# Scores of a dilated attention stage taken over a head's own 64 rows, two groups at once

### Which function is being tuned?

```python
q = (h @ w_q).reshape(bsz, seq, B_GROUPS, B_HEADS, B_HEAD_DIM)
q = _rms(q, q_gain[:, None, :]) * (B_HEAD_DIM ** -0.5)
...
        for g, (window, dil) in enumerate(zip(B_WINDOWS, B_DILATIONS)):
...
            s = jnp.einsum('birhd,bjrhd->bhrij', qb, kb).astype(f32) + biases[g][None, :, None]
...
            s = jnp.where(valid[None, None], s, -jnp.inf)
            lse = jax.nn.logsumexp(s, axis=-1)
            p = jnp.exp(s - lse[..., None]).astype(vb.dtype)
            o = jnp.einsum('bhrij,bjrhd->birhd', p, vb).reshape(bsz, B_BLOCK, B_HEADS, B_HEAD_DIM)
...
        wts = jax.nn.softmax(jnp.stack(lses), axis=0)
        o = jnp.einsum('gbqh,gbqhd->bqhd', wts, jnp.stack(outs))
```

### Which lines change?

The query tile keeps one copy, with both heads on their own halves. A score product takes the 64 rows of its head alone, placed at row 0 or 64 of TensorE. In the weights of group 1 the two heads of each pair change places (on the host, in the layout of the weights for queries and keys), so that group 0 and group 1 of a head lie on opposite halves. Scores of each group go to a PSUM bank of their own. Clearing the tile and the wait for it fall away.

```diff
@@ -479,7 +480,7 @@
 
     region = ExitStack()
     dl_t = sb("dl_t", [P, 2, 2 * T], F32, region)
-    dl_q = sb("dl_q", [P, GROUPS, 2, 2 * T], F32, region)
+    dl_q = sb("dl_q", [P, GROUPS, 2 * T], F32, region)
     dl_k = sb("dl_k", [P, 2, GROUPS, 2 * T], F32, region)
     dl_v = sb("dl_v", [P, 2, GROUPS, T // P, 4 * HD], F32, region)
     dl_bias = sb("dl_bias", [P, 2, GROUPS, T], F32, region)
@@ -537,6 +538,16 @@
         return ap[:, at0:at0 + GROUPS * keys].rearrange("p (g k) -> p g k", g=GROUPS)
 
     dl_ps = ps[:, DL_BANK:DL_BANK + 3, :].rearrange("p b n -> p (b n)")[:, 0:3 * GROUPS * P]
+
+    def dl_scores(keys):
+
+        at0 = 0 if keys == T else T
+        return ps[:, DL_BANK:DL_BANK + GROUPS, at0:at0 + keys]
+
+    def dl_rows(a, g):
+
+        odd = (a + (g == SWAPPED)) % 2
+        return slice(HD * odd, HD * (odd + 1))
 
 
     region = ExitStack()
@@ -980,10 +991,13 @@
                     if hd > 1 or a > 1:
                         pe.wait_ge(dl_PTd, hd if a == 0 else hd - 1)
                     first = T * (a // 2)
-                    for tile, keys in ((1, T), (0, P)):
-                        for g in range(GROUPS):
-                            mm = nc.tensor.matmul(dl_blocks(dl_ps, keys)[:, g, :], dl_q[:, g, a % 2, first + P * tile:first + P * (tile + 1)],
-                                                  dl_k[:, u % 2, g, first:first + keys], start=True, stop=True)
+                    for groups in ((0, SWAPPED), (2,)):
+                        for tile, keys in ((1, T), (0, P)):
+                            for g in groups:
+                                rows = dl_rows(a, g)
+                                mm = nc.tensor.matmul(dl_scores(keys)[:, g, :], dl_q[rows, g, first + P * tile:first + P * (tile + 1)],
+                                                      dl_k[rows, u % 2, g, first:first + keys], start=True, stop=True,
+                                                      tile_position=(rows.start, 0))
                     mm.then_inc(dl_scored, 1)
 
             pe.wait_ge(xk_ready, k_before[ek] + KC)
@@ -1850,10 +1864,8 @@
                     if j % 2 == 0:
                         if u:
                             dve.wait_ge(dl_scored, 4 * u)
-                        for odd in range(2):
-                            rows = slice(HD * odd, HD * (odd + 1))
-                            op = nc.vector.scalar_tensor_tensor(dl_q[rows, g, odd, :], dl_t[rows, slot % 2, :], q_gain[rows, g:g + 1],
-                                                                dl_rr[rows, :], ALU.mult, ALU.mult)
+                        op = nc.vector.scalar_tensor_tensor(dl_q[:, g, :], dl_t[:, slot % 2, :], q_gain[:, g:g + 1],
+                                                            dl_rr[:, :], ALU.mult, ALU.mult)
                     else:
                         if u > 1:
                             dve.wait_ge(dl_scored, 4 * (u - 1))
@@ -1879,14 +1891,13 @@
                         dve.wait_ge(dl_turned, hd - 1)
                     S = dl_S[:, hd % 2, :]
                     for tile, keys in ((1, T), (0, P)):
-                        nc.vector.tensor_tensor_reduce(dl_blocks(S, keys), dl_blocks(dl_ps, keys), dl_bias[:, hd % 2, :, T - keys:T],
+                        nc.vector.tensor_tensor_reduce(dl_blocks(S, keys), dl_scores(keys), dl_bias[:, hd % 2, :, T - keys:T],
                                                        1.0, -3.0e38, ALU.add, ALU.max, dl_max[:, hd % 2, tile:tile + 1]).then_inc(dl_biased, 1)
                     dve.wait_ge(dl_biased, 2 * hd + 2)
                     nc.vector.tensor_scalar(dl_nmax[:, hd % 2, :], dl_max[:, hd % 2, :], -1.0, None, ALU.mult).then_inc(dl_neg, 1)
 
             nc.vector.tensor_scalar(q_gain[:, :], aux[:, HG_NORM + 1 + GROUPS:HG_NORM + 1 + 2 * GROUPS], HD ** -0.5, None, ALU.mult).then_inc(q_gain_ready, 1)
             dve.wait_ge(q_gain_ready, 1)
-            dve.wait_ge(dl_zero, 1)
             stage_norm("dil", lambda: split_low(*ahead_of(st, 0, 0), (0,)))
             norm_columns(1, ek)
             for t in range(DL_TICKS):
@@ -2165,7 +2176,6 @@
 
         def dil():
             st = stages["dil"]
-            nc.gpsimd.memset(dl_q[:, :, :, :], 0.0).then_inc(dl_zero, 1)
             for point in range(2 * DL_TICKS):
                 t, half = divmod(point, 2)
                 for hd in dl_due(point, DL_SCALE):
@@ -2234,12 +2244,23 @@
 ]
 
 
+def swapped_heads(w):
+
+    w = np.array(w)
+    at0 = SWAPPED * HEADS * HD
+    group = w[..., at0:at0 + HEADS * HD]
+    w[..., at0:at0 + HEADS * HD] = group.reshape(*group.shape[:-1], HEADS // 2, 2, HD)[..., ::-1, :].reshape(group.shape)
+    return w
+
+
 def kernel(**inputs):
     import concourse.bacc as bacc
     from concourse.bass_utils import run_bass_kernel_spmd
 
     nc = bacc.Bacc("TRN2", target_bir_lowering=False, num_devices=1)
     arrays = {name: np.ascontiguousarray(inputs[name]) for name in INPUTS}
+    for name in ("b_w_q", "w_kv"):
+        arrays[name] = swapped_heads(arrays[name])
     arrays["consts"] = constants()
     io = {name: nc.dram_tensor(f"in_{name}", a.shape, F32, kind="ExternalInput").ap() for name, a in arrays.items()}
     io["out"] = nc.dram_tensor("out", (1, T, D), F32, kind="ExternalOutput").ap()
```

More of the change, by code:

```diff
@@ L46 @@
 QKV = GROUPS * HEADS * HD
+SWAPPED = 1
 A_HEADS = 8
@@ L499, in build_program @@
         sem(n) for n in ("dl_scored", "dl_biased", "dl_neg", "dl_exp", "dl_rd", "dl_sc0", "dl_sc1")]
-    dl_turned, dl_PTd, dl_pv, dl_ohi, dl_zero = [sem(n) for n in ("dl_turned", "dl_PTd", "dl_pv", "dl_ohi", "dl_zero")]
+    dl_turned, dl_PTd, dl_pv, dl_ohi = [sem(n) for n in ("dl_turned", "dl_PTd", "dl_pv", "dl_ohi")]
     DL_UNIT = 3 * GROUPS
```

### Where does the old version spend its time?

One profiled execution on the slowest core, in us unless ns is written; L12 is line 12 of the kernel. 1 busy time (PEld: TensorE's weight loads), 2 busy tenths in 40 slices (PEclk: granted clock), 3 DMA queues, 4 the chain that ended last, 5 costly groups with the idle time before them and its releaser, 6 DMA issues.

```text
span 2250.1 us, 39099 instructions
## 1 busy us (share of the span) xinstructions
PE 2195.8 (98%) x13971; PEld 1964.5 (87%) x13971; DVE 1650.3 (73%) x1920; ACT 1246.0 (55%) x1666; POOL 716.0 (32%) x547
## 2 busy tenths in 40 slices
PE   8999998999999999999999999999999999998998
PEld 6888998888888899899888888999888888887887
DVE  7876887887787667666887787644887688686873
ACT  5654654665665444454665466454665466445662
POOL 3431662442342211211343243200342244222432
PEclk9999999999999999999999999999999999999999
DMA  6665743665566544444466566544566566533662
GB/s 202 195 205 185 240 157 96 185 202 183 183 188 210 168 151 148 143 147 149 150 194 210 162 190 212 161 137 135 163 192 200 165 193 203 170 105 115 193 212 96
DMA packets 371155, 387.89 MB, mean 172 GB/s; under 512 B 11334, under 2 KB 366031, under 8 KB 371056
## 3 DMA queue, kind: packets, MB, share of 16 engines
q1 hardware_dynamic: 357104, 369.14, 52.7%
q10 hardware_dynamic: 13952, 17.41, 2.4%
HBM read 376.02 MB, written 10.49 MB: 172 GB/s over the span
## 4 chain that ended last, share of the span: by engine, by line
PE 84%; DVE 7%; issue 3%; ACT 2%; POOL 2%; ACTq 0%; DMA 0%; POOLq 0%; DVEq 0%
PE ps L789 42%; PE ps L790 22%; PE ps L743 3%; PE ps L745 3%; PE ps L744 3%; DVE wlo L1584 2%; DVE xg L1602 1%; PE ps L946 1%; PE ps L833 1%; PE ps L900 1%; PE ps L835 1%; PE ps L834 1%; PE ps L764 1%; PE ps L766 1%; PE ps L765 1%
## 5 line engine op out<-in xcount | busy, mean ns | idle before, releaser
L789 PE MATMUL ps<-xg,whi 128*128 128x512 f32 x2816 | 986.7, 395 | 10.2 <-DVE xg L1602 6.5
L1584 DVE TENSOR_TENSOR wlo<-raw,whi 128x1024 fp32r<-128x1024 f32 (+2 forms) x652 | 901.0, 1397 | 124.9 <-ACT whi L1213 124.8
L1213 ACT ACTIVATE whi<-raw 128x1024 fp32r<-128x1024 f32 (+2 forms) x652 | 720.9, 1114 | 229.8 <-PE ps L790 146.5
L790 PE MATMUL ps<-xg,wlo 128*128 128x256 f32 x2816 | 786.8, 279 | 0.0
L789 PEld LDWEIGHTS ps<-xg,whi 128*128 128x128 f32 x2816 | 528.5, 188 | 136.7 <-issue 8.3
L790 PEld LDWEIGHTS ps<-xg,wlo 128*128 128x128 f32 x2816 | 531.9, 189 | 0.2
L789 PE MATMUL ps<-hT,whi 128*128 128x512 f32 x1408 | 488.5, 392 | 0.0
L790 PE MATMUL ps<-hT,wlo 128*128 128x256 f32 x1408 | 393.5, 280 | 0.0
L789 PEld LDWEIGHTS ps<-hT,whi 128*128 128x128 f32 x1408 | 264.2, 188 | 58.4
L2113 POOL TENSOR_TENSOR gate_r<-gate,r 128x512 f32<-128x512 f32 x88 | 189.5, 2153 | 296.2 <-DVE gate L1662 296.2
L790 PEld LDWEIGHTS ps<-hT,wlo 128*128 128x128 f32 x1408 | 264.4, 188 | 0.0
(11 more groups left out here) (254 smaller groups left out, 3094.2 us busy)
## 6 DMA issues: line engine op xcount, KB each, us to landing
raw<-in_ffn_w_in SPq DMA_DIRECT2D x352, 512.0 KB, 3.5
raw<-in_ffn_w_out SPq DMA_DIRECT2D x64, 768.0 KB, 5.0
raw<-in_ffn_w_out SPq DMA_DIRECT2D x64, 640.0 KB, 5.0
raw<-in_w_kv SPq DMA_DIRECT2D x48, 512.0 KB, 4.3
raw<-in_a_w_in SPq DMA_DIRECT2D x32, 512.0 KB, 4.5
raw<-in_b_w_q SPq DMA_DIRECT2D x24, 512.0 KB, 3.9
raw<-in_sb_w_qkv SPq DMA_DIRECT2D x24, 512.0 KB, 4.2
bias_by_distance<-bias_rows ACTq DMA_DIRECT2D x12, 768.0 KB, 4.7
```

The source lines that it names most:

```text
L789: nc.tensor.matmul(out, whi[:, par, w], both, start=first and k == 0, stop=False)
L790: mm = nc.tensor.matmul(out[:, 0:T], wlo[:, par, w], both[:, 0:T], start=False, stop=last and k == total - 1)
L1213: nc.scalar.activation(whi[:, par, off:off + size], raw[:, 2 * par + half, :size], ACT.Copy).then_inc(hi_done, 1)
L1584: nc.vector.tensor_tensor(wlo[:, par, off:off + size], raw[:, 2 * par + half, :size], whi[:, par, off:off + size].bitcast(F32), ALU.subtra ...
```

### How long did it take before?

| | |
|---|---|
| time, median of 3 | 2254.9 us (2251.91 to 2255.04) |
| the profiled execution, its own time | 2251.88 us |
| its span | 2250.1 us |
| PE busy | 2195.8 us, 98% |
| DVE busy | 1650.3 us, 73% |
| ACT busy | 1246.0 us, 55% |
| POOL busy | 716.0 us, 32% |
| mean granted TensorE clock | 0.993 |

### What did the forecast say?

The prediction took TensorE's queue to set the pace: 16 heads' score bursts shortened by 0.55 us each save 8.8 us, giving 2246.1 us; with 1.5 us taken off the gain for weight loads it expected 2247.5 us, range 2242 to 2255.5.

### Did it help?

New time over old: 0.9965, so close to no change.

The changed kernel takes 2247.19 us (median of 7 runs, 2243.81 to 2251.23) against 2255.04 us before (7 runs, 2249.56 to 2261.61). The ratio is 0.9965 with a 95% interval of 0.9952 to 0.9978: 7.9 us, or 0.35%, faster.

What follows compares the result with a forecast made beforehand.

Steps and rivals of the forecast that it cites:

- halves overlap: Score products of groups 0 and 1 on opposite row halves run at once: 0.70 us for two, judged from value products.
- a burst would lose 0.55 us: A head's 12 score records: 0.70 + 0.63 = 1.33 us instead of 1.88, so 0.55 us less.
- the pair's 0.70 us: Time for two score groups at once, from 24 value-product records taking 2.10 us; one group alone 0.63 us.
- the weight loads might bound the pairs: Score products still load 128 columns per record, loads busy 30.2 us; only part gained, so 1.5 us taken off.
- the 8.8 us forecast: Saving over the score bursts of 16 heads at 0.55 us each, giving 2246.1 us before the deduction for loads.
- what TensorE is spared comes off almost whole: In the stage TensorE is busy 69.31 of 70.00 us, so time its queue saves should shorten the end almost fully.
- VectorE does not hold the queue up: VectorE, busy 47.14 of 70.00 us, loses 12 of 24 operations, some 9 us; this should count little.
- The other side: Row halves don't overlap, loads take as long, half/full switches cost about 0.1 us twice per head, 3 us: 2258 us.

### Why was the prediction right or wrong?

The main cause of the outcome: two score products on opposite halves of the array's rows run at once. With all else kept and only both groups of a head put on the same half, a head's burst (its 12 score records, up to the start of the product behind) took 2.16 us instead of 1.47 to 1.50, and the kernel 2255.79 us, no faster than before (ratio 1.0012, interval 1.0003 to 1.0022). With the overlap kept and VectorE's old number of operations and a clearing of the query tile put back, bursts kept their length, and the stretch from the first scores to the product behind the last grew by only 0.4 us.

That halves overlap: right. The forecast took it from the value products, which share the array by columns: 24 records in 2.10 us. The Trainium skill's page "TensorE: Matmul & The Clock Gate", in Part 3 on packing small matmuls by rows and columns, says the same of both forms: matmuls on different tiles run together, and the span of a pack is about that of one. The traces agree. The three groups of a head take 2.16 us one after another and 1.49 us with two of them paired; the 0.67 us between is about one group, whose share of the 1.88 us burst over whole rows had been 0.63.

That a burst would lose 0.55 us: mis-sized. It lost 0.42 on average (7.64 - 5.94 over four heads). The prediction named the switch between half and whole rows, but only in the case where nothing overlaps. It is paid in every case, at the ends of a burst: scores over half rows began 0.21 us behind the product ahead instead of 0.12, their second record came 0.32 us behind the first instead of 0.22, and the product behind came 0.20 us after the last record instead of 0.03; in between, records kept their distance. Together this is 0.37 us for a head, or 5.9 us for 16, measured with all records on one half. With opposite halves both ends are as long (0.21 us in, 0.20 us out). The value products from which the pair's 0.70 us was taken show the same 0.20 us at their end, but once for three pairs, so the forecast held only part of it. The Trainium skill's page "TensorEngine Tiling (Array Packing)", under Key Properties, states that changing the tiling mode drains TensorE; the longer gaps at both ends of a burst agree with that.

That the weight loads might bound the pairs, 1.5 us off: nothing shows it. The loads' busy time fell with the bursts, from 30.2 to 20.8 us, while one load took 186 ns instead of 190; on the same half it was 29.8. They overlap when they go to different halves, and the pairs followed each other at 0.21 us (256 columns) and 0.10 us (128 columns), no slower than single records. The 1.5 us happened to cover most of the 2.0 us by which the bursts fell short of the 8.8 us forecast.

That what TensorE is spared comes off almost whole, and that VectorE does not hold the queue up: this step failed. Bursts became 6.8 us shorter in all, the stretch only 4.0 (251.25 to 247.28 us). VectorE has time to spare on average, but in its order the split of a later slot's weights stood ahead of the first head's scores. With shorter bursts TensorE came for the freed PSUM room and for the transposes before VectorE was done: the second head's gap grew from 0.14 to 0.41 us in the first unit, and the transposes came 1.6 us later in all. With VectorE's bias and maximum of the first head put ahead of the split and nothing else changed, the transposes' delay went, the second head's gap fell to 0.21 us (the way into half rows, which stays), the third heads' wait for ScalarE's copy of the transposed scores fell from 2.6 to 0.6 us, and the stretch to 243.09 us. The saving in VectorE's busy time was indeed worth little; the place of its operations was not.

The total, 2247.5 us (2246.1 and 1.5, rounded), lies beside the measured 2247.19, but the steps do not add up to it, so that it came so close is in part luck. In the profiled executions the stretch accounts for 4.0 us of the 7.9, and TensorE's wait for GpSimd's squares ahead of the first scores for 0.5 more (1.2 to 0.7 us). What shortened that wait is not shown; with a clearing put back, of half the size, it was 0.7 us too. Where the rest lies stays open. Single executions differ by more than that: the kernel before ranged from 2247.96 to 2264.26 us over 29 runs, and five profiled executions reached the first score burst at between 800.22 and 805.69 us though almost everything ahead of it is the same. The lower end of the gain's interval, (1 - 0.9978) of 2255.04, is 5.0 us, not far above what the stretch and that wait show.

The other side, 2258 us without overlap, was close to what both groups on the same half gave (2255.79), though there most of the switching was hidden: the third heads' wait of 2.4 us fell away, and the stretch grew by 1.5 us, not by the 5.9 of the switching.

Not tried: opposite halves with the scores left in their old place, where two groups share a PSUM bank. The Trainium skill's page "TensorEngine Tiling (Array Packing)" says under Gotcha 1 that different row tiles cannot access one bank at the same time; no run here shows it.

### What carries over to other kernels?

Here products over half the array's rows gained only where a neighbour in the queue sat on the other half. Half rows alone took longer, 0.37 us for a burst, all of it at the burst's two ends. TensorE was busy for 99% of the stage, and still a shorter piece of its work came off only as far as VectorE's order allowed: look up what stands ahead of the answer in the next engine's program, not only that engine's share of busy time. When executions scatter by more than the gain, compare the stretch between two fixed instructions in the traces.

### What was not expected of the hardware?

An operation of VectorE over 64 rows took as long as one over 128 (766 and 792 ns on average for 512 elements to a row), so merging two halves into one halved its time; with that undone, and a clearing put back, the stretch of the scores grew by only 0.4 us. A burst of 12 score records over 64 rows on one half was 0.28 us longer than the same 12 over 128 rows (2.16 against 1.88 us), at the same granted clock (1.00 of full speed in both). The 0.28 us lie in the first step (0.32 against 0.22 us) and in the way out (0.20 against 0.03); the records between were no slower over half the rows.
